# The input stage of a two-block transformer kernel rebuilt, on one core

### What is the reference?

```python
q, k, v, qi, ki, wi = split(rms_norm(h, ln_attn_g[0]) @ w_in)     # h: 16 meta rows, then x
q, k = rms_norm(q, gq), rms_norm(k, gk)                            # per head
# for each block of 128 queries (A: first, B: second)
s = einsum('bqhd,bsd->bqhs', qi, ki) * 64 ** -0.5                  # 8 index heads
score = einsum('bqh,bqhs->bqs', wi, relu(s))                       # one score per query and key
_, idx = top_k(where(visible, score, -1e30), 64)
logits = q . k[idx] * scale + rel_table[rel_bucket(idx - qpos)]    # 8 heads, 2 key heads
out = softmax(where(valid, logits, -1e30)) @ v[idx]
h = h + out @ w_o
```

### Which lines change?

Part by part:

- x is turned into all eight PSUM banks without waiting. ACT rounds and DVE subtracts straight from the banks; DVE copies tiles 0 to 3 to `h`, ACT tiles 4 to 7 afterwards. The first weight blocks are split beside tiles 1, 3 and 7.
- The norm of the first layer: ACT squares the natural x with a running sum, one token tile behind each of the groups 1 to 3. DVE makes the mean squares in group 4; POOL's `norm(0, 0)` stands behind its first two table transfers; PE spreads the factors behind product 5. `token_squares("x", 0)` and `stat_sums(0, 0)` are gone. `x_nat` moves to the `skew` buffer.
- The table shrinks from 528 to 400 numbers a head. It is looked up behind product 1, shifted 16 times instead of 128, and read back by eight transfers of 16 partitions, 272 numbers a head.
- The index scores go behind products 6 to 12, two or three each, in three banks for block A and two for B.
- From group 6 on ACT squares the product from the bank and copies it out; DVE no longer does. ACT takes one of the two value copies.
- `topk`: 12 steps behind groups 9 to 17, two beside unit 0, one beside each of units 1 to 6. `keep` is now fp32r and is added to the logits by a matmul with the identity; POOL's addition goes.
- Attention A: 16 matmuls on x (`keep_warm`) follow the meta logits; the meta queries' steps are each moved four units later; the outputs' meta block uses all 128 rows, with zeros in the values below row 16.

The core of the diff:

```diff
-RELS = 528
+RELS = T + P
+SHIFTS = 16
@@
+        SKEW_IN = 16 * P // SHIFTS
+        INDEX = {6: [0, 1], 7: [2, 3, 4], 8: [5, 6, 7], 9: [8, 9], 10: [10, 11], 11: [12, 13],
+                 12: [14, 15]}
+        def INDEX_BANK(n):
+            return misc[n % 3] if n < 8 else misc[n % 2]
-        FIRST_BLOCKS = {2: 0, 4: 1, 6: 2}
+        FIRST_BLOCKS = {1: 0, 3: 1, 7: 2}
+        X_BANK = stream + misc
@@ PE, logits
+                    if att.name == "a":
+                        pe.wait_ge(keep_ready, TT[qt] + 1)
+                        ins = pe.matmul(LG_BANK[u % 2][0][:, lo:hi], ident_r,
+                                        keep[:, TT[qt], lo:hi], start=False, stop=True)
+            def keep_warm(dst, n):
+                for _ in range(n):
+                    pe.matmul(dst[:, 0:T], xh[:, 0, 0:P], xh[:, 1, :], start=True, stop=True)
@@ PE, outputs
-                    rows = TOK[bl][1] - TOK[bl][0]
+                    rows = P if att.name == "a" else TOK[bl][1] - TOK[bl][0]
@@ PE, attention
                     meta_logits(att, q_of)
+                    keep_warm(stream[2], 16)
                 logits(att, q_of, 1)
@@ PE, stage in
-                if g == 0:
-                    stat_sums(0, 0)
                 if g == 1:
+                    tables()
+                if g == 5:
                     rb_sums(0, 0)
-                if g == 2:
-                    tables()
@@
+                for n in INDEX.get(g, []):
+                    lo, hi = TOK["AB"[n // 8]]
+                    if n == 0:
+                        pe.wait_ge(rel_read, 1)
+                    elif n >= 8:
+                        pe.wait_ge(idx_relu, n - 1)
+                    elif n >= 3:
+                        pe.wait_ge(idx_relu, n - 2)
...
@@ ACT
+                if 1 <= g <= 3:
...
+                    act.activation(scr[0:n, 1088:2112], x_nat[0:n, TT[tt], :], ACT.Square,
+                                   accum_out=ms_all[0:n, TT[tt]:TT[tt] + 1]).then_inc(x_squared, 1)
+                if g >= 6:
...
+                    act.wait_ge(S["block_done"], s.n0 + g + 1)
+                    bk = stream[(s.t0 + g) % R][:, 0:T]
...
+                        act.activation(u_ring[:, k % 4, :], bk, ACT.Square).then_inc(a_sq, 1)
+                    act.activation(dst, bk, ACT.Copy).then_inc(S["tile_read"], 1)
+                for n in INDEX.get(g, []):
...
@@ POOL
-                done(pool, pool.tensor_tensor(dst, sk[:, 4 * half:4 * half + 4, o:o + hi],
-                                              g.to_broadcast([P, 4, hi]), ALU.mult), "pool")
-                pool.wait_ge(keep_ready, q + 1)
-                pool.tensor_tensor(dst, dst, keep[:, q, 0:hi].unsqueeze(1).to_broadcast([P, 4, hi]),
-                                   ALU.add).then_inc(bias_ready, 1)
+                pool.tensor_tensor(dst, sk[:, 4 * half:4 * half + 4, o:o + hi],
+                                   g.to_broadcast([P, 4, hi]), ALU.mult).then_inc(bias_ready, 1)
@@
-            token_squares("x", 0)
-            norm(0, 0)
...
+            norm(0, 0)
             pool.wait_ge(S["rel_stored"], 32)
+            for p0 in range(0, P, SHIFTS):
+                pool.dma_start(sk[p0:p0 + SHIFTS, :, :],
+                               bass.AP(rel_shifted.tensor, P - 1 - p0,
+                                       [[SHIFT_ROW, SHIFTS], [RELS, 8], [1, T]]))\
+                    .then_inc(S["skew_loaded"], 16)
@@ DVE
+                if g < 6:
+                    made(s, i, g)
...
-                if g == 16:
-                    dve.wait_ge(S["skew_loaded"], 16)
+                if g == 15:
+                    dve.wait_ge(S["skew_loaded"], SKEW_IN)
                     dve.memset(sk[0:64, :, 208:T], -NEG).then_inc(skew_masked, 1)
@@
-                if 9 <= g < 16:
-                    for _ in range(2):
-                        next(selection, None)
+                for _ in range({9: 1, 11: 1, 12: 1, 13: 2, 14: 2, 16: 2, 17: 3}.get(g, 0)):
+                    next(selection, None)
```

More of the change, by code:

```diff
@@ L559, in stat_sums @@
             def stat_sums(inst, t0):
-                pe.wait_ge(S["squares"], inst + 1)
+                pe.wait_ge(S["squares"], inst)
                 tiles = "AB" if t0 else "ABM"
@@ L787, in _ @@
                     ins.then_inc(wi_turned, 1)
[L788 to L799, removed]
+                for n in INDEX.get(g, []):
[6 more added lines that the diff above has]
+                        pe.wait_ge(idx_relu, n - 2)
+                    e = 64 * (n % 2)
+                    pe.matmul(INDEX_BANK(n)[:, 0:hi], qi[e:e + 64, n % 8 // 2, lo:hi],
+                              ki[e:e + 64, 0:hi], start=True, stop=True).then_inc(idx_sc, 1)
                 if g == 10:
@@ L1282, in _, with value_a @@
+            def value_a(eng, k):
+                for tt in "ABM":
+                    n = TOK[tt][1] - TOK[tt][0]
+                    ins = eng.activation(vn_a[0:n, TT[tt], P * k:P * (k + 1)],
+                                         misc[k][0:n, P * TT[tt]:P * TT[tt] + P], ACT.Copy,
+                                         scale=rcol(0, TT[tt])[0:n, :])
+                return ins
             stage("in", in_after)
@@ L1947, in scaled_eps, with first_mean_squares @@
                                             float(mul), None, ALU.mult), "dve")
+            def first_mean_squares():
+                dve.wait_ge(x_squared, 3)
+                ms = ms_all[:, 0:3]
+                dve.tensor_scalar(ms, ms, 1.0 / D, EPS, ALU.mult, ALU.add)\
+                   .then_inc(S["mean_sq"], 1)
+                own("mean_sq", 1)
+                done(dve, dve.tensor_scalar(em_all[:, 0:3], ms, EPS, None, ALU.mult), "dve")
             def in_after(s, i, g):
+                if g == 4:
+                    first_mean_squares()
+                if g == 6:
+                    norm_row(0, 0)
                 if g == 0:
-                    norm("in", 0)
-                if g == 1:
                     dve.wait_ge(S["lam_loaded"], 16)
@@ L2037, in rest_of_selection @@
                     query_sums(att_a, 1)
-                if 2 <= u < 8:
+                if u < 7:
                     next(selection, None)
-                if u == 12:
+                if u == 0:
+                    next(selection, None)
+                if u == 16:
                     dve.wait_ge(att_a.mo0, att_a.meta + 1)
```

212 lines of the change are left out of this document (105 added, 107 removed).

### Where does the old version spend its time?

How to read it: one execution, slowest core, us unless ns; L and a number is a source line. 1 busy time by engine, 2 the same in 40 slices (tenths; PEclk the granted TensorE clock), 3 DMA queues, 4 the chain that set the end, 5 groups by cost and what they waited for, 6 DMA issues and landing times.

```text
span 1427.5 us, 27173 instructions
## 1 busy us (share of the span) xinstructions
PE 1359.4 (95%) x8880; PEld 1232.2 (86%) x8880; DVE 1002.7 (70%) x1615; ACT 657.8 (46%) x1052; POOL 502.1 (35%) x488
## 2 busy tenths in 40 slices
PE   6898999999999998999999999989999989899997
PEld 5796899999999876999988789878888887688886
DVE  4576369996656565699976578789965665699752
ACT  3333345554443354466654445445544455355442
POOL 4034035553102321255531013249811100399422
PEclk8995699999999957999999999999999999999999
DMA  5740146665555300466666655656666541466662
GB/s 134 225 134 15 28 136 176 176 176 172 167 164 148 104 1 9 137 191 180 176 174 210 192 152 163 176 149 191 191 179 197 162 119 53 119 193 191 201 195 82
DMA packets 404179, 211.95 MB, mean 148 GB/s; under 512 B 21320, under 2 KB 398424, under 8 KB 403968
## 3 DMA queue, kind: packets, MB, share of 16 engines
q1 hardware_dynamic: 402176, 204.36, 49.9%
q0 software_dynamic: 880, 5.00, 1.0%
q10 hardware_dynamic: 1040, 1.50, 0.3%
HBM read 209.74 MB, written 3.23 MB: 149 GB/s over the span
## 4 chain that ended last, share of the span: by engine, by line
PE 84%; DVE 8%; POOL 3%; issue 2%; ACT 2%; DMA 1%; DVEq 0%; ACTq 0%; SPq 0%; POOLq 0%
PE bank L507 21%; PE bank L501 13%; PE bank L502 12%; PE bank L503 12%; PE bank L508 11%; PE bank L636 3%; DVE w_lo L1648 2%; PE bank L611 2%; PE bank L624 1%; PE bank L606 1%; PE bank L960 1%; PE bank L961 1%; PE bank L962 1%; PE bank L594 1%; DMA w_raw<-in_w_in_a_dram 1%
## 5 line engine op out<-in xcount | busy, mean ns | idle before, releaser
L1648 DVE TENSOR_TENSOR w_lo<-w_raw,w_hi 128x1024 fp32r<-128x1024 f32 x391 | 504.4, 1304 | 29.3 <-ACT w_hi L1129 28.8
L1129 ACT ACTIVATE w_hi<-w_raw 128x1024 fp32r<-128x1024 f32 x391 | 410.7, 1052 | 164.3 <-PE bank L503 59.6
L501 PE MATMUL bank<-split_x,w_lo 128*128 128x272 f32 (+2 forms) x1128 | 332.9, 295 | 7.5 <-DVE split_x L1715 5.3
L502 PE MATMUL bank<-split_x,w_hi 128*128 128x272 f32 (+2 forms) x1128 | 326.5, 289 | 0.0
L503 PE MATMUL bank<-split_x,w_hi 128*128 128x272 f32 (+2 forms) x1128 | 326.5, 289 | 0.0
L507 PE MATMUL bank<-split_w,w_hi 128*128 128x512 f32 x880 | 306.8, 393 | 3.4 <-DVE w_lo L1648 1.8
L508 PE MATMUL bank<-split_w,w_lo 128*128 128x256 f32 x880 | 246.2, 280 | 0.0
L501 PEld LDWEIGHTS bank<-split_x,w_lo 128*128 128x128 f32 x1128 | 216.4, 192 | 10.7 <-DVE split_x L1715 6.0
L502 PEld LDWEIGHTS bank<-split_x,w_hi 128*128 128x128 f32 x1128 | 216.5, 192 | 0.3
L503 PEld LDWEIGHTS bank<-split_x,w_hi 128*128 128x128 f32 x1128 | 216.4, 192 | 0.3
L507 PEld LDWEIGHTS bank<-split_w,w_hi 128*128 128x128 f32 x880 | 164.8, 187 | 41.7 <-issue 3.9
(11 more groups left out here) (260 smaller groups left out, 1927.6 us busy)
## 6 DMA issues: line engine op xcount, KB each, us to landing
w_raw<-in_mlp_w_dram SPq DMA_DIRECT2D x256, 256.0 KB, 3.1
w_raw<-in_w_up_dram SPq DMA_DIRECT2D x176, 256.0 KB, 3.2
w_raw<-in_w_down_dram SPq DMA_DIRECT2D x64, 256.0 KB, 3.3
w_raw<-in_a_w_in_dram SPq DMA_DIRECT2D x64, 256.0 KB, 3.4
w_raw<-in_w_in_a_dram SPq DMA_DIRECT2D x34, 256.0 KB, 4.3
w_raw<-in_w_kv_b_dram SPq DMA_DIRECT2D x32, 256.0 KB, 3.2
w_raw<-in_a_w_out_dram SPq DMA_DIRECT2D x32, 256.0 KB, 3.1
w_raw<-in_w_down_dram SPq DMA_DIRECT2D x32, 192.0 KB, 4.1
```

Source lines behind the costliest of these rows:

```text
L501: pe.matmul(dst, lo, mov_h, start=first, stop=False)
L502: pe.matmul(dst, hi, mov_l, start=False, stop=False)
L1129: act.activation(w_hi[:, n % R, :], w_raw[:, n % R, :], ACT.Copy)\
L1648: dve.tensor_tensor(w_lo[:, n % R, :], w_raw[:, n % R, :], w_hi[:, n % R, :].bitcast(F32), ALU.subtract)\
```

### How fast was the old version?

| what | us |
|---|---|
| median of three timed runs | 1440.89 |
| the three runs | 1441.32, 1440.89, 1421.84 |
| the profiled execution, its own time | 1429.34 |
| its span, first to last instruction | 1427.5 |
| mean granted TensorE clock in it | 0.94 of 2.4 GHz |

### Faster or slower?

New time over old: 0.968, so faster.

Four executions of the changed kernel have a median of 1383.85 us (1380.73 to 1396.93), four of the kernel before beside them 1441.11; the ratio is 0.968, with an interval of 0.962 to 0.9739. The profiled execution has a span of 1380.0 us (time 1381.84) where that of the kernel before had 1427.5: 47.5 us less. The forecast was 1395.4. Some executions of one kernel run one or two per cent longer at a lower granted clock; the ratios leave these out, the medians do not.

A forecast was written before the change was run, and what follows sets the result against it. The first 163 us, input stage and attention A, were taken as late, the input stage by waits, not work. Savings 17.4 + 18.5 + 2 = 37.9 from 1429.34 give 1391.4, plus 4 carried on: 1395.4 us; range 1380 to 1422.

The forecast's parts named there:

- Input stage, -17.4: Products 0 to 17 up to the first logits: waits fall away, 17.4 us saved, first logits at about 87 us.
- Index scores spread out: Input stage, product 3 to first logits: two or three scores behind each of products 6 to 12, -7.3 us (-4 to -8).
- Attention, -18.5: Attention A, first logits to first `wo_a` matmul: full clock and no mask or bias waits, -18.5 us (-22 to -15).
- full rows in the meta block of the outputs: Attention A's outputs: the added rows bring no more columns, so no time.
- Rival 1: Attention A: clock falls and stays down, gain there only 2.5 us, none in `wo_a`; 1413.4 us, chance 0.22.
- Rival 2: Attention A: clock falls at the meta scores and returns in mid attention, half of the difference; 1404 us, chance 0.14.
- Mask as a matmul: Attention A: first-bias and second-mask waits leave the path; one single-pass matmul a unit is added, 0.06 to 0.11 us at full clock.
- The 2 us for hand-offs: Attention A: a charge of 2 us for hand-offs not seen, within the -18.5.
- Rival 4: Input stage: eight bias table transfers land in turn, ending at 116 us, and the clock falls; 1446 us, chance 0.05.
- Nothing behind `wo_a`: From `wo_a` on the change touches nothing; any difference behind it would show the forecast wrong.

### Why was the prediction right, and where only by its sum?

- *Input stage, -17.4.* Measured -16.8, and the parts held: -10.3 for product 3, of which 6.6 by the norm's wait alone. "Index scores spread out", -7.3, was right in sum (-6.5) but not by its name: bunching them again gives 2.7 us back. Of the other 3.8 us the trace of before names 3.0: TensorE's longest wait for ScalarE, behind the weight block of the earlier trace rows. That the smaller table ended that stall is not shown: a table of the old kind, 1600 KB written, did not bring it back on TensorE, and in the kernel before with the norm's sums moved, which has the whole old table, the same wait is 0.73 us.
- *Attention, -18.5.* Measured -22.8. The failed step is "full rows in the meta block of the outputs (no more columns, so no time)". With 16 rows the block takes 0.43 us more at half clock, and the clock, once down, stays there for some 40 us: attention A takes 53.6 us without rows and warming, and in the kernel before the rows alone give 13.7 us. My reason for the full clock, that the waits go, was not what holds it: it fell without the warming, and in three profiles with it, and came back. That the forecast's full clock held is in part luck: the edit that brings it back was in the change, but not in my sum.
- *Rival 1, the clock falls and stays down.* Its price was good: 56 us for attention A, and the kernel with 16 rows took 53.6. The row that it rested on, PE busy for 10 of 10 us at half clock, hid the pauses at each change of the row count, which the weight loads show. Against it stood the third attention, which holds 2.4 GHz in the earlier trace rows; in four of the fourteen profiles it does not. Rival 2 (falls, returns) is what happened without warming, and it cost nothing, since DVE sets the pace there.
- *Mask as a matmul.* Worth 7.2 us, 7.0 of it in four port meetings. I had charged 1.5 us for the three bias passes that stay; in the trace they cost 1.1, from scalings of 0.90, 0.56 and 0.55 us in place of 0.29. The 2 us for hand-offs were not needed. Units 8 to 15 take 1.58 us (109.47, 111.05, 112.64) against 1.88 taken from the third attention, whose unit has the 64-row product with its pauses; that gives 2.4 us of the 4.3 that I was short. The two charges, 3.5 us where 1.1 was measured, give the rest and 0.5 us more.
- *Rival 4, the table late.* It fell: the last bias pass that the first logits need ends at 83.4 us, four before them. But its "went by size more than by a fixed cost" does not follow from the earlier trace rows, where 2112 and 1600 KB land in almost the same time; the load that I put between 27 and 42 us ended at 47.1.
- *Nothing behind `wo_a`.* Wrong by 5.7 us in this pair of profiles. Attention B gives 2.9 of it (70.16 to 67.22), and the three runs made from the kernel before ran it in 66.2 to 68.4, so I put that part down to the execution and not to the change. The other 2.8 are not explained.

### What carries over to other kernels?

A matmul over 16 of 128 rows among full ones is not free: pad the block with zero rows, and look at the time from its start to the next matmul's. When the granted clock stays low while TensorE is busy all the time by the page, read the weight loads for hidden pauses before filling the open ones with dummies: once the clock is down these run at half clock as well and delay the work. And an edit priced at nothing deserves its own bound from both sides: put alone into the kernel before, this one was worth 13.7 us.

### What did the runs show of the hardware that I had not expected?

Fewer rows made an output group slower: 1.28 us against 0.85 to the next matmul at half clock. The Trainium skill ("TensorE: Matmul & The Clock Gate", Why this matters for your kernels) says that a single matmul over 32 rows takes the same time as a full one. In this chain, where 16-row and 128-row blocks alternate, that does not carry over, and no run here shows a 16-row matmul of 128 columns among its like. The loss lies at the changes of the row count: there the weights were loaded behind the matmul before, after 0.22 us of idle, and not beside it.

The granted clock came back 3 to 10 us behind a wait wherever attention A had 128 rows, and not for some 40 us where it had 16, with PE busy all the time by the page but pausing at each change of rows. Attention C, with 64-row products, stayed down for some 37 us in the same way. Whether the pauses or the rows hold the clock down was not told apart, and 12 us of full rows without a pause in attention B did not bring it back either. And two DVE instructions on 16 partitions took 1.78 and 2.21 us beside POOL's passes over 128, 0.28 alone: a short instruction pays as much as a long one.
